# Attention chunk of a streaming encoder step: both halves of a level in one exp, one update and one product, copied two levels later from two PSUM banks

## The chip, the cores and the metric

One NeuronCore of a Trainium2 chip runs the whole program. The metric is the device time of one execution in microseconds (us). Engines: PE (TensorE), DVE (VectorE), ACT (ScalarE), POOL (GpSimd), SP (SyncE, which here issues DMAs).

## What is computed

One layer over 1152 token positions: 1024 of a prompt and 8 streams of 16 new tokens. A modulated input `h` (1024 channels) goes through a token mixer and then a gated MLP. The part that the change touches is the gated linear recurrence of the mixer (4 heads, 128 x 128 state per head):

```
b = cumsum(logf)                                   # per channel, over the tokens of a block
o_inter = (q * exp(b)) @ S
decay = exp(where(causal, b[t] - b[s], -inf))
A[t, s] = sum_k decay[t, s, k] * k[s, k] * q[t, k]
o = o_inter + A @ v
S_new = exp(b_last) * S + (k * exp(b_last - b)).T @ v
o = rmsnorm(o, a_norm) * silu(g)
```

Beside it runs a short convolution `y = b * conv3(c * v)` on 512 channels, whose inputs b, c and v are products of `h` with `w_in`.

## The kernel before

Tensors lie with channels on the 128 partitions and tokens along them. A projection tile (128 output channels, all 1152 tokens) is one `ws.product` (L157 to L172): the weight is split by POOL into two fp32r halves (`split`, L147), and for each of 3 token groups of 384 the PE makes three **runs** of 8 matmuls, 27 runs for three tiles. Behind each run a hook `between(run)` may put other matmuls. POOL splits the tile after the next one as soon as the last group of a tile is through: it reads and writes 128 x 1024 elements twice (L153, L155).

The prompt's 8 chunks of 128 tokens are worked off in 4 **turns** of 27 runs, two chunks each, while the same 27 runs compute one 128-channel block of c, v and b for the convolution (PSUM tile `p_ring`). Two turns are one round of a hardware loop. The 8 streams are one chunk of the stage before (`p_g`), with 4 levels instead of 7.

A chunk is done by levels, since decay differences cannot be taken over the whole chunk at once. At level l blocks of 2^l tokens are paired: `decay_in` (R) holds the running log decay from a block's start, `decay_out` (L) that to its end. Per level and chunk:

- ACT (`chunk_act`) takes exp of the right halves of R and of the left halves of L, 128 x 256 each (L723, L725);
- DVE (`chunk_dve`) extends L (L781) and R (L784) to the double block length, which is what the exps of the next level wait for, then multiplies exp by q (L788) and by k (L790);
- PE (`chunk_step`) makes 4 matmuls of 64 columns into `p_levels` (L852);
- DVE copies them by a mask into the attention matrix A (`take`, L770). At level l it takes the product of level l-1, so it waits in the middle of its own level for the PE; and the PE's matmuls of level l wait for that copy, since both halves of `p_levels` lie in one bank.

After the levels ACT takes exp of whole L and R (L732, L733), DVE makes the decayed k and q (L799, L801), PE transposes the decayed k (step "kd", L827), multiplies A with v and q with the state (step "o", L836 and L1199), makes the state update (step "state", L1203) and the norm's mean square (step "ms", L845); DVE updates the state (L1126) and writes the normed output over q (L805). Only then may the next chunk clear L (L751) and start its first exp.

The runs behind which the 12 steps of the two chunks stand are written by hand:

```python
FIRST = (0, 1, 2, 3, 5, 6, 7, 8, 9, 10, 11, 12)
SECOND = (13, 14, 15, 17, 18, 20, 21, 22, 23, 24, 25, 26)
names = ("in", *range(LEVELS), "kd", "o", "state", "ms")
```

The convolution's vector work is hung into the second chunk's levels by `conv_branch` (L1167): inputs at levels 0 to 2, a tap over 1024 tokens at each of levels 3 to 5, and at level 6 three taps over the 128 stream tokens (L246, L248) and two history copies (L1151, L1152). `b_out` (L1158, three times) ends the turn. In the first chunk ACT copies the three c groups out of PSUM (`c_out`, L1101) at levels 2, 4 and 6.

Of the kernel before, what the change touches and what calls it, by code (L numbers as in the profile page):

```python
# [20 lines left out]
P = 128  # L21
# [3 lines left out]
ALU = mybir.AluOpType  # L25
# [18 lines left out]
def build_trunk(nc, io):  # L44
# [5 lines left out]
    H = AW // P  # L50
# [135 lines left out]
    with top:  # L186
# [480 lines left out]
        R = sb(rec, "decay_in", [P, 2, HW])  # L667
        Kc = sb(rec, "k_chunk", [P, 2, HW])
        Vc = sb(rec, "v_chunk", [P, 2, HW])
        L = sb(rec, "decay_out", [P, HW])  # L670
        Er = sb(rec, "exp_in", [P, 2, HW // 2])
        El = sb(rec, "exp_out", [P, 2, HW // 2])
        Ql = sb(rec, "q_level", [P, 2, HW // 2])
        Kl = sb(rec, "k_level", [P, 2, HW])
        Qb = sb(rec, "q_decayed", [P, HW])
        Kd = sb(rec, "k_decayed", [P, HW])
# [7 lines left out]
        pl = pb(rec, "p_levels", [P, 2, HW // 2])  # L684
        pt = pb(rec, "p_tokens", [P, 512])
        po = pb(rec, "p_readout", [P, 512])
        px = pb(rec, "p_shared", [P, 512])
        a_norm = cols[:, o_an:o_an + 1]
# [11 lines left out]
        def load_chunk(sp, x, u, s, tok, tile):  # L700

            if tile is not None:
                hold(sp, x + "on", tile + 1)
                hold(sp, x + "state", tile * H + 1)
            for dst, n in ((Kc, 0), (R, 1), (Vc, 2)):
                sp.dma_start(heads(dst[:, s, :]), kfv_scratch[n, :, :, tok]).then_inc(sem(f"{x}in{s}"), 16)

        def chunk_in(eng, x, u, s):
            eng.wait_ge(sem(f"{x}in{s}"), u * 48 + 48)

        def chunk_act(act, x, u, s, levels, at_level):

            c = u * 2 + s
            r = R[:, s, :]
            chunk_in(act, x, u, s)
            for l in range(levels):
                if l == 0:
                    act.wait_ge(sem(x + "L0"), c + 1)
                else:
                    act.wait_ge(sem(x + "upd"), c * (2 * levels) + 2 * l)  # L720
                if l >= 2:
                    act.wait_ge(sem(x + "prod"), c * (2 * levels) + 2 * (l - 1))
# [8 lines left out]
            act.wait_ge(sem(x + "upd"), c * (2 * levels) + 2 * levels)  # L731
            act.activation(L[:, :], L[:, :], ACT.Exp).then_inc(sem(x + "exf"), 1)  # L732
            act.activation(r, r, ACT.Exp).then_inc(sem(x + "exf"), 1)  # L733
# [11 lines left out]
        def chunk_dve(dve, x, u, s, tok, levels, state_update, at_level):  # L745

            c = u * 2 + s
            L2, T1 = 2 * levels, levels + 1
            R_, K_, Q_ = R[:, s, :], Kc[:, s, :], Q[:, :, tok]
            dve.wait_ge(sem(x + "fin"), c * 2 + 1)  # L750
# [11 lines left out]
            def take(l):  # L762
# [7 lines left out]
                dve.copy_predicated(out, mask, pl[:, l % 2, :].rearrange("p (h n t) -> p h n t", h=H, t=hh)) \  # L770
                    .then_inc(sem(x + "taken"), 1)

            for l in range(levels):
                r, k, lo = blocks(R_, l), blocks(K_, l), blocks(L[:, :], l)
                q = Q_.rearrange("p h (n two t) -> p h n two t", two=2, t=1 << l)
                n, hh = HW >> (l + 1), 1 << l
                half = lambda ap: ap.rearrange("p (n t) -> p n t", t=hh)
                quad = lambda ap: ap.rearrange("p (h n t) -> p h n t", h=H, t=hh)
                dve.wait_ge(sem(x + "ex"), c * L2 + 2 * l + 2)

                dve.tensor_tensor(lo[:, :, 0, :], lo[:, :, 0, :], r[:, :, 1, hh - 1:hh].to_broadcast([P, n, hh]),  # L781
                                  ALU.add).then_inc(sem(x + "upd"), 1)
                dve.wait_ge(sem(x + "upd"), c * L2 + 2 * l + 1)
# [1045 lines left out]
```

## Time and profile before

| | |
|---|---|
| median of 3 runs | 2021.4 us (2020.13 to 2027.13) |
| profiled execution, span from its first to its last instruction | 2021.1 us |
| PE busy / weight loads | 1849.2 us (91%) / 1694.3 us (84%) |
| DVE busy | 871.4 us (43%) |
| POOL busy | 622.8 us (31%) |
| ACT busy | 404.4 us (20%) |
| mean granted TensorE clock | 0.962 of 2.4 GHz |
| chain that ended last | PE 40%, made of the MLP's products (p_up 27%, p_down 13%) |

The table is the page's own sum over the whole span. The stage with the prompt's chunks runs from the first `p_ring` product at 388.9 us to the first `p_mix` product at 711.6 us. In a timeline row the first two numbers are the start and the length, xN is the number of instructions merged, and square brackets give the idle time of that engine before the row and what ended it. `PE` rows are matmuls, whose ends are modelled; from start to start they are exact.

### The profile page before, as it was taken

The numbers are of one execution on the slowest core, as the hardware profiler recorded it, in microseconds if no ns is written. First come the engines' busy times: TensorE is split into PE (matmuls) and PEld (weight loads), VectorE is DVE, ScalarE is ACT, GpSimd is POOL, SyncE is SP. The second block draws the span as 40 slices with busy tenths as digits, with TensorE's granted clock in tenths as the row PEclk, the third lists the DMA queues.
The fourth block names the chain that finished last, engine by engine and source line by source line (L and its number), as shares of the span: only waits on it lengthen the run. The fifth ranks groups of instructions, "written<-read, shape, count | busy, mean of one in ns | idle before, by whom it ended". The sixth has DMA issues, their size and how long they took to land. (4 is left out here: it accounts for less than half of the span.)

```text
span 2021.1 us, 26109 instructions
## 1 busy us (share of the span) xinstructions
PE 1849.2 (91%) x9986; PEld 1694.3 (84%) x9986; DVE 871.4 (43%) x1103; ACT 404.4 (20%) x617; POOL 622.8 (31%) x297
## 2 busy tenths in 40 slices
PE   6499989888789899999988779999999999999996
PEld 2378779788778799999966679999999999999994
DVE  2511113465666620021143354554555564564556
ACT  5222221122222221110033311011111101101103
POOL 0412232111111123333324444333333432432424
PEclk9799998999998999999999989999999999999998
DMA  8153433301201011121121221101101101101204
GB/s 287 56 167 134 146 106 92 103 27 37 64 27 38 11 47 36 42 84 36 31 94 73 94 73 63 42 21 62 42 21 62 42 21 62 46 26 53 83 21 150
DMA packets 159277, 137.40 MB, mean 68 GB/s; under 512 B 4511, under 2 KB 143422, under 8 KB 159220
## 3 DMA queue, kind: packets, MB, share of 16 engines
q1 hardware_dynamic: 156142, 124.69, 19.8%
q10 hardware_dynamic: 3078, 11.95, 1.6%
q8 instruction: 36, 0.59, 0.1%
q14 instruction: 21, 0.17, 0.0%
HBM read 117.21 MB, written 19.41 MB: 68 GB/s over the span
## 5 line engine op out<-in xcount | busy, mean ns | idle before, releaser
L168 PE MATMUL p_up<-h,wup_halves 128*128 128x384 f32 x3168 | 553.0, 337 | 5.7 <-SPq L124 5.7
L168 PEld LDWEIGHTS p_up<-h,wup_halves 128*128 128x128 f32 x3168 | 551.4, 189 | 6.8 <-issue 6.0
L153 POOL TENSOR_TENSOR ws_halves<-ws_raw,ones 128x1024 fp32r<-128x1024 f32 (+1 forms) x60 | 102.2, 1703 | 738.7 <-PE p_ring L168 266.7
L1670 PE MATMUL p_down<-w_down_halves,mlp_hidden 128*128 128x512 f32 x1188 | 275.9, 393 | 6.4 <-DVE mlp_hidden L1752 3.4
L1670 PEld LDWEIGHTS p_down<-w_down_halves,mlp_hidden 128*128 128x128 f32 x1188 | 223.6, 189 | 56.1 <-DVE middle L1758 6.9
L168 PE MATMUL p_mix<-h,ws_halves 128*128 128x384 f32 x1152 | 206.1, 338 | 10.6 <-SPq L124 6.6
L168 PEld LDWEIGHTS p_mix<-h,ws_halves 128*128 128x128 f32 x1152 | 203.4, 191 | 11.7 <-issue 11.7
L168 PE MATMUL p_ring<-h,ws_halves 128*128 128x384 f32 x864 | 188.4, 365 | 7.9 <-SPq L124 5.2
L1758 DVE TENSOR_TENSOR middle<-middle,p_down 128x512 f32<-128x512 f32 x198 | 135.5, 687 | 121.4 <-PE p_down L1670 118.2
L168 PE MATMUL p_proj<-h,ws_halves 128*128 128x384 f32 x864 | 155.5, 339 | 24.1 <-SPq L533 24.1
L168 PEld LDWEIGHTS p_proj<-h,ws_halves 128*128 128x128 f32 x864 | 152.0, 191 | 28.5 <-SPq L533 24.2
L153 POOL TENSOR_TENSOR wup_halves<-wup_raw,ones 128x1024 fp32r<-128x1024 f32 x44 | 83.4, 1894 | 294.4 <-PE p_up L168 294.4
L168 PEld LDWEIGHTS p_ring<-h,ws_halves 128*128 128x128 f32 x864 | 158.3, 202 | 11.9 <-issue 6.3
L155 POOL TENSOR_TENSOR ws_halves<-ws_raw,ws_halves 128x1024 fp32r<-128x1024 f32 (+1 forms) x60 | 127.7, 2129 | 4.7
L155 POOL TENSOR_TENSOR wup_halves<-wup_raw,wup_halves 128x1024 fp32r<-128x1024 f32 x44 | 109.8, 2496 | 3.5
L246 DVE TENSOR_SCALAR gate_conv<-gate_in,q 128x1024 f32<-128x1024 f32 x22 | 39.2, 1784 | 149.0 <-ACT q L1699 149.0
L1639 POOL TENSOR_TENSOR w_down_halves<-w_down_raw,ones 128x2048 fp32r<-128x2048 f32 x11 | 40.7, 3703 | 201.3 <-PE p_down L1670 201.3
L168 PE MATMUL p_mix<-branch,ws_halves 128*128 128x384 f32 x576 | 102.4, 334 | 0.0
L168 PEld LDWEIGHTS p_mix<-branch,ws_halves 128*128 128x128 f32 x576 | 100.1, 188 | 0.0
L852 PEld LDWEIGHTS p_levels<-q_level,k_level 128*128 128x128 f32 x480 | 66.1, 206 | 39.5 <-DVE attention L770 22.9
L852 PE MATMUL p_levels<-q_level,k_level 128*128 128x64 f32 x480 | 67.2, 287 | 33.5 <-DVE attention L770 19.1
L1510 PE MATMUL p_m<-w_o_halves,h 128*128 128x512 f32 x384 | 94.5, 406 | 0.0
(216 smaller groups left out, 1833.7 us busy)
## 6 DMA issues: line engine op xcount, KB each, us to landing
wup_raw<-w_up SPq DMA_DIRECT2D x44, 512.0 KB, 3.9
w_ada_chunk<-w_ada SPq DMA_DIRECT2D x16, 1024.0 KB, 5.3
ws_raw<-w_in SPq DMA_DIRECT2D x28, 512.0 KB, 6.5
w_down_raw<-w_down SPq DMA_DIRECT2D x11, 1024.0 KB, 6.1
w_ada_halves<-w_ada SPq DMA_DIRECT2D x4, 2048.0 KB, 10.8
ws_raw<-w_bgate SPq DMA_DIRECT2D x16, 512.0 KB, 3.9
k_logf_v_scratch<-middle ACTq DMA_DIRECT2D x12, 576.0 KB, 2.9
x_after_mixer_scratch<-x_tile_mid SPq DMA_DIRECT2D x9, 512.0 KB, 2.6
```

The source lines that it names most:

```text
L153: pool.tensor_tensor(hi, raw, ones[:, 0:1].to_broadcast([P, k * P]), ALU.mult).then_inc(sem(self.name + "_hi"), 1)
L155: pool.tensor_tensor(lo, raw, f32(hi), ALU.subtract).then_inc(sem(self.name + "_lo"), 1)
L168: last = pe.matmul(out[:, 0:G], self.halves[:, s, a, kt * P:(kt + 1) * P], moving[:, b, kt, g * G:(g + 1) * G], start=(j == 0 and kt == 0) ...
L246: link(dve.tensor_scalar(out, tap, w[0], None, ALU.mult))
L852: last = pe.matmul(pl[:, l % 2, hd * P // 2:(hd + 1) * P // 2], head(Kl[:, l % 2, :], hd), Ql[:, l % 2, hd * P // 2:(hd + 1) * P // 2], st ...
L1510: last = pe.matmul(pm[:, s, half, :], z_slot(s)[:, a, k, :], wo[:, b, k, half * HALF:(half + 1) * HALF], start=(j == 0 and k == 0), stop=( ...
L1639: pool.tensor_tensor(hi, wd_raw[:, :, :], ones[:, 0:1].unsqueeze(1).to_broadcast([P, 2, D]), ALU.mult).then_inc(sem("wd_hi"), 1)
L1670: last = pe.matmul(pdn[:, half, :], ff[:, a, f, t * P:(t + 1) * P], wd[:, b, f, half * HALF:(half + 1) * HALF], start=(j == 0 and f == 0), ...
L1758: dve.tensor_tensor(part, part, pdn[:, n % 2, :], ALU.add).then_inc(sem("down_free"), 1)
```

## The change

R and L become one tensor `decays` of three parts (two of R, one of L); k and q of a chunk lie side by side in `k_q_chunk`, so q is now copied from its tensor by a fourth DMA per chunk. With that the two halves of a level are one access pattern of two blocks at a fixed distance (`pair_view`): one exp of 128 x 512, one update, one product. The even levels' products go to `p_levels`, the odd ones' to the first half of `p_tokens`, which also takes the transposes of v and of the decayed k. `take` is two levels behind instead of one; the last two copies stand after the decayed product. The steps' runs are new, the convolution's inputs are at levels 1 to 3, its taps over the prompt at 4 to 6, and what stood at level 6 follows after the second chunk's output. The matmuls of a level read q in its double-length layout, with a stride.

```diff
-        for dst, n in ((Kc, 0), (R, 1), (Vc, 2)):
-                sp.dma_start(heads(dst[:, s, :]), kfv_scratch[n, :, :, tok]).then_inc(sem(f"{x}in{s}"), 16)
+            for dst, src in ((KQ[:, s, 0, :], kfv_scratch[0, :, :, tok]), (RL[:, s, :], kfv_scratch[1, :, :, tok]),
+                             (KQ[:, s, 1, :], Q[:, :, tok]), (Vc[:, s, :], kfv_scratch[2, :, :, tok])):
+                sp.dma_start(heads(dst), src).then_inc(sem(f"{x}in{s}"), 16)
...
+        def decays_of(s, l):
+            hh, at_l, at_r = 1 << l, 2 * HW, s * HW
+            n = HW >> (l + 1)
+            moved = pair_view(RL[:, :, :], at_l, at_r - at_l + hh, [[2 * hh, n], [1, hh]])
+            ends = pair_view(RL[:, :, :], at_r + 2 * hh - 1, -hh, [[2 * hh, n], [0, hh]])
+            return moved, ends
...
-                act.activation(Er[:, l % 2, :].rearrange("p (n t) -> p n t", t=1 << l),
-                               blocks(r, l)[:, :, 1, :], ACT.Exp).then_inc(sem(x + "ex"), 1)
-                act.activation(El[:, l % 2, :].rearrange("p (n t) -> p n t", t=1 << l),
-                               blocks(L[:, :], l)[:, :, 0, :], ACT.Exp).then_inc(sem(x + "ex"), 1)
-                if l == 1:
+                act.activation(E[:, l % 2].rearrange("p a (n t) -> p a n t", t=1 << l), decays_of(s, l)[0], ACT.Exp) \
+                    .then_inc(sem(x + "ex"), 1)
+                if l == 0:
                     act.wait_ge(sem(x + "vT"), c + 1)
                     act.activation(vt[:, :], pt[:, :], ACT.Copy).then_inc(sem(x + "vt"), 1)
                 at_level(l)
-            act.activation(L[:, :], L[:, :], ACT.Exp).then_inc(sem(x + "exf"), 1)
-            act.activation(r, r, ACT.Exp).then_inc(sem(x + "exf"), 1)
+            act.activation(whole_decays(s), whole_decays(s), ACT.Exp).then_inc(sem(x + "exf"), 1)
...
             for l in range(levels):
+                moved, ends = decays_of(s, l)
+                dve.wait_ge(sem(x + "ex"), c * levels + l + 1)
+                dve.tensor_tensor(moved, moved, ends, ALU.add).then_inc(sem(x + "upd"), 1)
                 if l >= 2:
                     dve.wait_ge(sem(x + "lev"), c * levels + (l - 1))
+                dve.tensor_tensor(level_of(KQl[:, :, :, :], (l % 2) * 2 * HW, l),
+                                  E[:, l % 2].rearrange("p a (n t) -> p a n t", t=1 << l),
+                                  level_of(KQ[:, :, :, :], s * 2 * HW, l), ALU.mult).then_inc(sem(x + "prod"), 1)
-                if l == 0:
+                if l == 1:
                     take_diagonal()
-                else:
-                    take(l - 1)
+                elif l >= 2:
+                    take(l - 2)
                 at_level(l)
-            dve.wait_ge(sem(x + "exf"), c * 2 + 1)
-            dve.tensor_tensor(Kd[:, :], L[:, :], K_, ALU.mult).then_inc(sem(x + "fin"), 1)
-            dve.wait_ge(sem(x + "exf"), c * 2 + 2)
-            dve.tensor_tensor(heads(Qb[:, :]), heads(R_), Q_, ALU.mult).then_inc(sem(x + "fin"), 1)
+            dve.wait_ge(sem(x + "exf"), c + 1)
+            dve.tensor_tensor(KQd[:, :, :], whole_decays(s), KQ[:, s], ALU.mult).then_inc(sem(x + "fin"), 1)
+            take(levels - 2)
             take(levels - 1)
...
             elif step == "kd":
-                pe.wait_ge(sem(x + "fin"), c * 2 + 2)
-                pe.wait_ge(sem(x + "vt"), c + 1)
+                pe.wait_ge(sem(x + "fin"), c + 2)
+                pe.wait_ge(sem(x + "taken"), c * T1 + (T1 + (1 if levels % 2 == 0 else 0)))
...
-                    last = pe.matmul(pl[:, l % 2, hd * P // 2:(hd + 1) * P // 2], head(Kl[:, l % 2, :], hd),
-                                     Ql[:, l % 2, hd * P // 2:(hd + 1) * P // 2], start=True, stop=True)
+                    q = blocks(head(KQl[:, l % 2, 1, :], hd), l)[:, :, 1, :]
+                    last = pe.matmul(pl[l % 2][:, hd * P // 2:(hd + 1) * P // 2].rearrange("p (n t) -> p n t", t=1 << l),
+                                     head(KQl[:, l % 2, 0, :], hd), q, start=True, stop=True)
...
                         def conv_branch(l):
                             if l == 0:
                                 history_in()
-                            elif l == 1:
-                                conv_in(0)
-                                conv_in(1)
-                            elif l == 2:
-                                conv_in(2)
-                            elif l < LEVELS - 1:
-                                conv[l - 3]()
+                            elif l <= NG:
+                                conv_in(l - 1)
                             else:
-                                for step in conv[3:]:
-                                    step()
-                                histories()
+                                conv[l - NG - 1]()
...
                         chunk_dve(dve, "p_", j, 1, bass.ds(j * (2 * P) + P, P), LEVELS, state(1), conv_branch)
+                        for step in conv[3:]:
+                            step()
+                        histories()
                         b_out()
...
-                    FIRST = (0, 1, 2, 3, 5, 6, 7, 8, 9, 10, 11, 12)
-                    SECOND = (13, 14, 15, 17, 18, 20, 21, 22, 23, 24, 25, 26)
+                    FIRST = (0, 1, 2, 3, 4, 5, 6, 7, 9, 10, 10, 11)
+                    SECOND = (12, 13, 14, 15, 17, 18, 20, 21, 23, 24, 24, 25)
```

How the instructions move. DVE, second chunk of a turn, from the last level's products to the first `b_out`, before:

```order
L788 TENSOR_TENSOR q_level<-exp_in,q 128x256
L790 TENSOR_TENSOR k_level<-exp_out,k_chunk 128x4x64
...
L770 COPY_PREDICATED attention<-level_masks,p_levels 128x8x32
L246 TENSOR_SCALAR conv_out<-conv_in_samples,conv_taps 128x128
...
L1152 TENSOR_SCALAR new_conv<-conv_in 128x2
L41 REGISTER_ALU
L799 TENSOR_TENSOR k_decayed<-decay_out,k_chunk 128x512
...
L1126 SCALAR_TENSOR_TENSOR state<-state,decay_in,p_shared 128x128 x4
L805 SCALAR_TENSOR_TENSOR q<-p_readout,param_cols,k_decayed 128x4x128
...
L1158 TENSOR_TENSOR middle<-p_ring,conv_out 128x384
```

And with the change:

```order
L796 TENSOR_TENSOR k_q_level<-exp_decays,k_q_chunk 128x2x4x64
...
L248 SCALAR_TENSOR_TENSOR conv_out<-conv_in,conv_taps,conv_out 128x1024
L41 REGISTER_ALU
L805 TENSOR_TENSOR k_q_decayed<-decays,k_q_chunk 128x1024
...
L1137 SCALAR_TENSOR_TENSOR state<-state,decays,p_shared 128x128 x4
L810 ISA
L810 SCALAR_TENSOR_TENSOR q<-p_readout,param_cols,k_q_decayed 128x4x128
L246 TENSOR_SCALAR conv_out<-conv_in_samples,conv_taps 128x128
...
L1163 TENSOR_SCALAR new_conv<-conv_in 128x2
...
L1169 TENSOR_TENSOR middle<-p_ring,conv_out 128x384
```

The three stream taps and the two history copies (L246 to L1163) have moved from ahead of the decayed products to between the chunk's output (L810) and `b_out` (L1169).

PE, end of a turn's first chunk, before:

```order
L168 MATMUL p_ring<-h,ws_halves 128x384 x8
L848 REGISTER_ALU
L850 REGISTER_ALU
L852 MATMUL p_levels<-q_level,k_level 128x64 x4
L162 REGISTER_ALU
L168 MATMUL p_ring<-h,ws_halves 128x384 x8
L824 ISA
L827 MATMUL p_tokens<-ident,k_decayed 128x128 x4
L168 MATMUL p_ring<-h,ws_halves 128x384 x8
```

And with the change:

```order
L863 MATMUL p_levels<-k_q_level 128x64 x4
L168 MATMUL p_ring<-h,ws_halves 128x384 x8
L162 REGISTER_ALU
L168 MATMUL p_ring<-h,ws_halves 128x384 x8
L829 REGISTER_ALU
L830 REGISTER_ALU
L832 MATMUL p_tokens<-ident,k_q_decayed 128x128 x4
L168 MATMUL p_ring<-h,ws_halves 128x384 x8
```

The last level now stands one run earlier, so two runs instead of one lie between it and the transposes of the decayed k, with no attention work between those two.

## Rows read from the trace of the kernel before

**Rows 1.** Stretch: us, busy (x) of PE, PEld, DVE, ACT, POOL, clock, DMA
```profile
388.90:711.60 322.70, 270.58 (x1648) 255.31 (x1648) 196.46 (x420) 80.43 (x182) 52.63 (x24) 0.93 0.15 40
```

**Rows 2.** Waits of PE, 380 to 720 us: us in total, times, longest
```profile
PE p_levels L852 <- DVE attention L770: 19.1, 12, 3.5
PE p_levels L852 <- DVE k_level L790: 14.4, 7, 3.6
```

**Rows 3.** Timeline of PE where nothing is waited for, first chunk
```profile
409.90 1.00 PE L852 MATMUL p_levels<-q_level,k_level 128*128 128x64 f32 x8
410.71 1.63 PE L168 MATMUL p_ring<-h,ws_halves 128*128 128x384 f32 x8
412.18 1.00 PE L852 MATMUL p_levels<-q_level,k_level 128*128 128x64 f32 x8
```

**Rows 4.** Timelines of POOL and DVE, second chunk, behind a tile's last run
```profile
440.19 1.89 POOL L153 TENSOR_TENSOR ws_halves<-ws_raw,ones 128x1024 fp32r<-128x1024 f32 x1 [20.81 <-PE p_ring L168]
442.16 2.40 POOL L155 TENSOR_TENSOR ws_halves<-ws_raw,ws_halves 128x1024 fp32r<-128x1024 f32 x1
...
441.02 1.34 DVE L781 TENSOR_TENSOR decay_out<-decay_out,decay_in 128x256 f32<-128x256 f32 x1
442.40 2.45 DVE L784 TENSOR_TENSOR decay_in<-decay_in 128x256 f32<-128x256 f32 x1
```

**Rows 5.** Timelines of POOL, PE and DVE, end of the first turn
```profile
466.15 1.90 POOL L153 TENSOR_TENSOR ws_halves<-ws_raw,ones 128x1024 fp32r<-128x1024 f32 x1 [21.59 <-PE p_ring L168]
...
465.90 1.11 PE L845 MATMUL p_shared<-q_decayed,ones 128*128 128x512 f32 x2
...
474.72 1.97 PE L852 MATMUL p_levels<-q_level,k_level 128*128 128x64 f32 x8 [3.55 <-DVE k_level L790]
...
468.44 0.75 DVE L805 SCALAR_TENSOR_TENSOR q<-p_readout,param_cols,k_decayed 128x512 f32 x1 [2.61 <-ACT k_decayed L743]
469.11 0.55 DVE L1158 TENSOR_TENSOR middle<-p_ring,conv_out 128x384 f32 x1
...
470.88 0.56 DVE L1158 TENSOR_TENSOR middle<-p_ring,conv_out 128x384 f32 x1 [0.33 <-DVE middle L1158]
```

**Rows 6.** Timeline of DVE, level 6 of the second chunk to its last copy
```profile
456.05 0.28 DVE L246 TENSOR_SCALAR conv_out<-conv_in_samples,conv_taps 128x128 f32<-128x128 f32 x1
...
457.57 0.17 DVE L1152 TENSOR_SCALAR new_conv<-conv_in 128x2 f32 x1
...
458.38 0.68 DVE L801 TENSOR_TENSOR q_decayed<-decay_in,q 128x512 f32<-128x512 f32 x1
458.98 0.44 DVE L770 COPY_PREDICATED attention<-level_masks,p_levels 128x256 f32<-128x256 uint32 x1
```

**Rows 7.** Timelines of POOL, ACT and PE, end of the first chunk
```profile
414.70 1.89 POOL L153 TENSOR_TENSOR ws_halves<-ws_raw,ones 128x1024 fp32r<-128x1024 f32 x1 [26.53 <-PE p_ring L168]
...
414.66 0.49 ACT L1101 ACTIVATE conv_out<-p_ring 128x384 f32<-128x384 f32 x1 [3.83 <-PE p_ring L168]
415.34 0.63 ACT L732 ACTIVATE decay_out<-decay_out 128x512 f32<-128x512 f32 x1 [0.19 <-ACT conv_out L1101]
...
417.20 0.66 PE L827 MATMUL p_tokens<-ident,k_decayed 128*128 128x128 f32 x4 [0.29 <-DVE k_decayed L799]
...
420.52 0.46 PE L836 MATMUL p_readout<-attention,v_tokens 128*128 128x128 f32 x2 [1.26 <-DVE attention L770]
```

**Rows 8.** Groups of instructions, same stage: count, busy us, mean ns, idle before
```profile
L723 ACT ACTIVATE exp_in<-decay_in 128x256 f32<-128x256 f32 x56 | 23.6, 422 | 109.6 <-DVE decay_in L784 83.0 <-DVE decay_out L751 21.3 <-DMA v_chunk<-k_logf_v_scratch 5.2
...
L790 DVE TENSOR_TENSOR k_level<-exp_out,k_chunk 128x256 f32<-128x256 f32 x56 | 23.4, 418 | 0.0
```

**Rows 9.** Timeline of PE, first level of the second chunk
```profile
432.40 1.10 PE L852 MATMUL p_levels<-q_level,k_level 128*128 128x64 f32 x8 [1.08 <-DVE k_level L790]
```

**Rows 10.** Stretch behind the turn's end, columns as in rows 1
```profile
474.70:480.60 5.90, 5.88 (x24) 5.88 (x24) 4.08 (x10) 2.40 (x7) 0.00 (x0) 0.50 0.63 159
```

**Rows 11.** Timeline of SP, first chunk's loads
```profile
390.37 0.63 SPq L706 DMA_DIRECT2D v_chunk<-k_logf_v_scratch  x1
```

More of the change, by code:

```diff
@@ L747, in chunk_dve @@
             c = u * 2 + s
-            L2, T1 = 2 * levels, levels + 1
-            R_, K_, Q_ = R[:, s, :], Kc[:, s, :], Q[:, :, tok]
-            dve.wait_ge(sem(x + "fin"), c * 2 + 1)
+            T1 = levels + 1
+            Q_ = Q[:, :, tok]
+            dve.wait_ge(sem(x + "fin"), c + 1)
             dve.memset(L[:, :], 0.0).then_inc(sem(x + "L0"), 1)
@@ L776, in chunk_dve @@
[L776 to L783, printed above, removed]
@@ L806, in chunk_dve, with chunk_step @@
                 .then_inc(sem(x + "on"), 1)
-        def chunk_step(pe, x, u, s, tok, levels, step, inter, state_product):
+        def chunk_step(pe, x, u, s, levels, step, inter, state_product):
             c = u * 2 + s
@@ L820, in chunk_step @@
                 for hd in range(H):
-                    last = pe.matmul(head(px, hd), head(Kc[:, s, :], hd), Q[:, hd, tok], start=True, stop=True)
+                    last = pe.matmul(head(px, hd), head(KQ[:, s, 0, :], hd), head(KQ[:, s, 1, :], hd), start=True, stop=True)
                 last.then_inc(sem(x + "diag"), 1)
             elif step == "kd":
-                pe.wait_ge(sem(x + "fin"), c * 2 + 2)
-                pe.wait_ge(sem(x + "vt"), c + 1)
+                pe.wait_ge(sem(x + "fin"), c + 2)
+                pe.wait_ge(sem(x + "taken"), c * T1 + (T1 + (1 if levels % 2 == 0 else 0)))
                 for hd in range(H):
@@ L1191, in _ @@
                 def _(pe):
-                    FIRST = (0, 1, 2, 3, 5, 6, 7, 8, 9, 10, 11, 12)
-                    SECOND = (13, 14, 15, 17, 18, 20, 21, 22, 23, 24, 25, 26)
+                    FIRST = (0, 1, 2, 3, 4, 5, 6, 7, 9, 10, 10, 11)
+                    SECOND = (12, 13, 14, 15, 17, 18, 20, 21, 23, 24, 24, 25)
                     names = ("in", *range(LEVELS), "kd", "o", "state", "ms")
-                    steps = {run: (c, step) for c, runs in enumerate((FIRST, SECOND)) for run, step in zip(runs, names)}
+                    steps = {}
+                    for c, runs in enumerate((FIRST, SECOND)):
+                        for run, step in zip(runs, names):
+                            steps.setdefault(run, []).append((c, step))
                     def inter(hd):
@@ L1210, in between @@
                             def between(run):
-                                c, step = steps.get(n * 9 + run, (0, None))
-                                if step is not None:
-                                    tok = bass.ds(i * (4 * P) + (jj * 2 + c) * P, P)
-                                    chunk_step(pe, "p_", i * 2 + jj, c, tok, LEVELS, step, inter, state_product)
+                                for c, step in steps.get(n * 9 + run, ()):
+                                    chunk_step(pe, "p_", i * 2 + jj, c, LEVELS, step, inter, state_product)
                             ws.product(pe, *slot(i, q), KD, h,
```

69 lines of the change are left out of this document (35 added, 34 removed).

## The prediction, made before the changed kernel was run

> **What bounds the kernel now.** I read busy time by stage first. In the stage of the prompt's chunks the PE is busy for 270.6 of 322.7 us at a granted clock of 0.93 [rows 1]; the change touches only this stage and, lightly, the one before. The view of waits then says what fills the rest: the PE's level products wait 19.1 us for DVE's masked copies (12 times) and 14.4 us for DVE's products (7 times) [rows 2]. DVE is busy for only 196 us [rows 1], so it is late, not full. Where nothing is late, a run and a level take 2.28 us together (409.90 to 412.18), a run alone about 1.4 (1.47 to the start of the next product) [rows 3]. Last I read where the long waits sit. There are seven of about 3.5 us: four in the second chunk, behind the second tile's last run, and three at a turn's end; the longest in each view is 3.5 and 3.6 us [rows 2].
>
> **What makes the middle wait.** The reader should see two engines taking turns [rows 4]: DVE's update L781 starts at 441.02 while POOL's split runs until 442.08, and ends at 442.36; the next update starts at 442.40 and takes 2.45 us instead of 0.42 [rows 8], ending 0.29 us behind POOL's second operation (444.56). A DVE operation with two SBUF inputs is held until the POOL operation is over. The output multiplication L805, which reads PSUM, starts at 468.44 inside a split as well and takes 0.75 us, and the first L1158 its 0.55 [rows 5]: they are not held. So what matters is which DVE operations stand in the 4.3 us behind each tile's last run.
>
> **The turn's end, 3 times.** Let M be the start of "ms". Now the last run lies ahead of it: output from M+2.5 to M+3.3, three L1158 from M+3.2 to M+5.5, next level product at M+8.8 (474.72-465.90), of which 3.55 are waited for; POOL splits from M+0.25 [rows 5]. After the change "ms" stands one run earlier, so POOL starts at about M+2.5 (0.25, a run of 1.4, and 0.9 for "ms", an estimate from its row of 1.11 that overlaps the next) and has its operations until M+4.4 and, M+4.5 on, 6.8. Behind the output DVE now has the stream taps and history copies, 1.7 us when free (456.05 to 457.74) [rows 6]. They read SBUF alone. The first tap waits for POOL's first operation, until M+4.6; the second for the second one (which the tap has put off a little), until M+7.2; the third tap and the copies end at M+8.2. From the first L1158 to the level product it is 5.6 us now [rows 5]; the merged exp, update and product save about 0.35 of it (two 0.42 against 0.63, twice two 0.42 against 0.68 [rows 6 to 8]). The level product comes at M+13.5. The turn is longer by 13.5 - 8.8 - 1.4 (the run that now lies inside) = 3.3 us. Three times: **+10**.
>
> **The stage's end.** The next stage waits for DVE's last L1158: M+5.5 now, M+8.2+2.3 = M+10.5 then; 10.5 - 5.5 - 1.4 = **+3.6**.
>
> **First chunk, 4 times.** Let R be POOL's start (414.70). "kd" comes at R+2.5 and "o" at R+5.8 after a wait of 1.26 for the last copy [rows 7]. Then: ACT's third c copy ends at R+0.45, as now; one exp of 128x1024 follows, 1.05 us by the slope from 0.42 at 256 [rows 8] to 0.63 at 512 elements [rows 7], so DVE starts at R+1.6, inside POOL's first operation. The merged product of 1024 is 1.2 alone (slope 0.42 to 0.68); held, it ends at R+1.9+1.05 = R+2.95. "kd" now waits for the copy of level 5 too (0.44 [rows 6]): R+3.4. "o" follows 2.1 later without a wait, at R+5.5, but a level product that now lies in this stretch (0.9) has gone ahead of it: +0.5 net. And level 5 gets a wait that it hadn't: it stands one run earlier than before, while ACT's second c copy still waits for its run; copy 0.49, exp 0.63, update 0.6, product 0.7, masked copy 0.44 and some 0.4 of handovers are 3.2 against the PE's 2.28: +0.9. Together 4 x 1.4 = **+5.6**.
>
> **Second chunk, 4 times.** What the change is good at. Of the 12 waits for a copy the four long ones take 14; the other eight take 5.1, and 0.3 more each when taken between weight loads, since matmul ends are modelled: 7.5 us go. The wait ahead of level 0 (1.08 [rows 9]) loses 0.35 as above: 1.4. But level 2 waits anew: from level 0's product on DVE has about 5.5 us (setup 1.05, update, product and diagonal copy 1.85, a convolution input 0.7, update, product and copy 1.9) against 2 x 2.28: +0.9, so 3.8 back. The long wait stays: the split starts behind the same run, and level 4's update and product are held as L781 and L784 are now. Sum **-5.1**.
>
> **Small terms.** A fourth load per chunk: 0.63 in SP's queue [rows 11], hidden but for the first chunk, **+0.65**. If its landing were hidden too, 0. The exps, now 56 of 512 elements, lie in DVE's shadow. The stream chunk: its PE has no wait for DVE at levels now; 0. PE's level products now read q with a stride: no row shows such a read. Below: 0, since a level is 8 weight loads and 64 columns are the smaller part; above: 0.35 on each of 56, +20, if the columns cost double and showed in full. I take 0. For merged operations with short inner runs the rows give 0.61 to 0.68 per 512; I take that, but keep double at the two lowest levels as an end (+10).
>
> **Clock.** Behind the wait at the turn's end the granted clock is 0.50, the level of 1.2 GHz, for the 5.9 us from 474.70 on [rows 10]: 3 us lost. No row tells whether a wait twice as long makes that stretch longer; more long waits (the one ahead of "kd") may bring new ones. Between 0 and half of that stretch's loss, 1.5 us, for each of the 8 chunks, I take **+2** in all.
>
> Sum: 10 + 3.6 + 5.6 - 5.1 + 0.65 + 2 = 16.8. The profiled execution has a span of 2021.1 us, the median of the runs is 2021.4: **2038 us**.
>
> **Two rules beside this.** The Trainium skill (VectorE: DVE Perf Modes, "The TRN2 errata") has a fixed price per instruction, 151 cycles at 0.96 GHz for an fp32 `tensor_tensor`: a merge would save 0.157 us. The rows agree for operations that stand alone (2 x 0.42 - 0.68); by that rule alone, 112 merges save 17.6 us and the time would be 2003.8. The Trainium skill (SBUF - State Buffer, "SBUF: two separate sides") lets a split also hold one-input operations in the fast mode, such as the first tap; no row of this stage shows that, and the second tap has two inputs anyway.
>
> **Rivals.** (1) The merges pay in full: DVE's operations mostly stand alone behind a semaphore, so each of 56 x 2 pairs saves 2 x 0.42 - 0.68 = 0.16 us of a path that DVE sets, and decoupled copies let DVE run ahead of the splits: -18, **2003.5**. It decides if DVE gets two levels ahead by the mid split. Against it: DVE waits there for the third convolution input, which comes with the very run that starts POOL. Chance 0.11. (2) The tail is not held by POOL, or finds a gap: the turn's end is then 1.7 - 0.35 - 1.4 = 0, the stage's end +0.3, and 5.6 - 5.1 + 0.65 + 1 stay: **2024**. For it: taps are short. Against: rows 4. Chance 0.14. (3) Strided reads or short runs cost what I set to 0, +10 to +20 on top, and the PE's levels become the bound: **2050**. Chance 0.15. The forecast itself: 0.60.
>
> **Range and chances.** Less than 0.5% (10 us) can't be told from no change here. Rival 1 is faster (0.11), rival 2 and a thin edge of the forecast same (0.15), the rest slower (0.74). The range leaves out rival 1 and the upper part of rival 3: 2018 to 2050.
>
> **What would show it.** Right: at each turn's end a DVE row of a stream tap of 2 us or more beside POOL's split, and a PE wait of about 7 us ahead of level 0; the mid wait still near 3.5; a wait above 2 us ahead of "kd" in first chunks; no waits ahead of levels 1 and 6 of the second. Wrong: taps of 0.3 us at the turn's end (rival 2), mid waits under 1 us (rival 1), a run and a level apart by more than 2.28 us where nothing waits (rival 3).

## The result and the profile after

| | before | changed |
|---|---|---|
| median | 2022.5 us (8 runs) | 2036.7 us (8 runs, 2030.2 to 2040.9) |
| profiled span | 2021.1 us | 2035.4 us |
| first `p_ring` to first `p_mix` product | 322.7 us | 335.1 us |

The ratio is 1.0062, 95% interval [1.0046, 1.0078]: slower by some 12.5 us, where 2038 was forecast (the two medians lie 14.2 apart). Of the 14.3 us between the spans 12.4 arise in this stage; 3.9 lie before it, in a part that differs from run to run (its end lies between 386.7 and 392.8 us in the kernels below), and 2.0 are given back behind it. So the stage's length is the sharper measure, and it is compared from here on.

The stage in the changed kernel, columns as in [rows 1]:

```profile
392.80:727.90 335.10, 271.61 (x1649) 257.85 (x1649) 185.83 (x300) 74.52 (x118) 55.81 (x24) 0.91 0.17 45
```

DVE has 120 instructions fewer than in [rows 1] and is busy for 10.6 us less, and the stage is longer. The waits of PE in it (total us, times, longest), against [rows 2]:

```profile
PE p_levels L863 <- DVE k_q_level L796: 23.7, 7, 7.1
PE p_levels L863 <- DVE attention L786: 13.5, 4, 3.4
PE p_mix L168 <- SPq L124: 10.3, 1, 10.3
PE p_tokens L832 <- DVE attention L786: 8.3, 4, 2.1
PE p_ring L168 <- SPq L124: 5.2, 1, 5.2
PE p_tokens L822 <- DMA v_chunk<-k_logf_v_scratch: 3.9, 1, 3.9
PE p_tokens L863 <- DVE attention L786: 1.9, 4, 0.5
```

The twelve waits for a copy have shrunk to four long ones (13.5 us) and four short ones. The waits for a product grew from 14.4 to 23.7 us, and the transposes of "kd" wait for 8.3 us instead of 1.2. The first turn's end shows where. DVE, POOL and PE, timelines of the changed kernel:

```profile
472.11 0.75 DVE L810 SCALAR_TENSOR_TENSOR q<-p_readout,param_cols,k_q_decayed 128x512 f32 x1 [2.72 <-ACT k_q_decayed L759]
472.78 1.26 DVE L246 TENSOR_SCALAR conv_out<-conv_in_samples,conv_taps 128x128 f32<-128x128 f32 x1
474.07 2.87 DVE L248 SCALAR_TENSOR_TENSOR conv_out<-conv_in_samples,conv_taps,conv_out 128x128 f32<-128x128 f32 x2
...
477.83 0.56 DVE L1169 TENSOR_TENSOR middle<-p_ring,conv_out 128x384 f32 x1 [0.26 <-DVE new_conv L1163]
```

```profile
472.06 1.89 POOL L153 TENSOR_TENSOR ws_halves<-ws_raw,ones 128x1024 fp32r<-128x1024 f32 x1 [22.12 <-PE p_ring L168]
474.03 2.37 POOL L155 TENSOR_TENSOR ws_halves<-ws_raw,ws_halves 128x1024 fp32r<-128x1024 f32 x1
```

```profile
469.46 1.11 PE L851 MATMUL p_shared<-k_q_decayed,ones 128*128 128x512 f32 x2
...
483.17 1.97 PE L863 MATMUL p_levels<-k_q_level 128*128 128x64 f32 x8 [7.05 <-DVE k_q_level L796]
```

A tap over 128 tokens that takes 0.28 us alone [rows 6] takes 1.26 beside POOL's first operation, and two more take 2.87 beside the second. The first of three output products starts 5.7 us behind L810 (472.11 to 477.83); in [rows 5] it was 0.67 us behind L805. From the start of "ms" to the next level product it is 13.7 us, where it was 8.8.

### The profile page after: what moved, and what is told of

It reads as the page before. It is cut to its first block and busy times, and to the rows that moved or that the text cites. A ratio compares the mean times of both kernels' runs of the same rounds, so it can differ in the third digit from the quotient of the medians.

```text
span 2035.4 us, 25693 instructions
## 1 busy us (share of the span) xinstructions
PE 1851.6 (91%) x9986; PEld 1696.3 (83%) x9986; DVE 858.5 (42%) x974; ACT 397.8 (20%) x548; POOL 626.7 (31%) x297
## 5 line engine op out<-in xcount | busy, mean ns | idle before, releaser
L168 PE MATMUL p_mix<-h,ws_halves 128*128 128x384 f32 x1152 | 205.2, 337 | 13.2 <-SPq L124 10.3
L246 DVE TENSOR_SCALAR gate_conv<-gate_in,q 128x1024 f32<-128x1024 f32 x22 | 39.2, 1784 | 148.7 <-ACT q L1707 148.7
L1518 PEld LDWEIGHTS p_m<-w_o_halves,h 128*128 128x128 f32 x384 | 73.8, 194 | 17.7
L1713 ACT ACTIVATE mlp_hidden<-gate_conv 128x1152 fp32r<-128x1152 f32 x22 | 25.7, 1170 | 315.3 <-PE p_down L1678 266.5
```

Source lines behind the costliest of these rows:

```text
L168: last = pe.matmul(out[:, 0:G], self.halves[:, s, a, kt * P:(kt + 1) * P], moving[:, b, kt, g * G:(g + 1) * G], start=(j == 0 and kt == 0) ...
L246: link(dve.tensor_scalar(out, tap, w[0], None, ALU.mult))
L1518: last = pe.matmul(pm[:, s, half, :], z_slot(s)[:, a, k, :], wo[:, b, k, half * HALF:(half + 1) * HALF], start=(j == 0 and k == 0), stop=( ...
L1713: act.activation(ff[:, 0, f, :], y[:, :], ACT.Copy).then_inc(sem("ff_hi"), 1)
```

## The experiments

Every kernel was compared with the kernel before on the same chip, but the rows come from three chips, so that small differences between rows are read from the ratios and the stage. The stage column is the length of this stage in the profiled execution (before: 322.7, changed: 335.1). The fourth row, of 1990.1 us, is the base of the last five.

| kernel | median us | ratio to before, 95% | stage us |
|---|---|---|---|
| change, tail in a gap | 2013.2 | 0.9946 [0.9925, 0.9966] | 311.3 |
| before, tail at the end | 2037.8 | 1.0065 [1.0046, 1.0084] | 338.1 |
| change, old runs | 2003.7 | 0.9898 [0.9876, 0.9920] | 308.2 |
| change, old runs, tail in a gap | 1990.1 | 0.9828 [0.9807, 0.9848] | 289.4 |
| change, short splits | 2006.6 | 0.9925 [0.9904, 0.9946] | 305.2 |
| before, short splits | 1992.5 | 0.9847 [0.9826, 0.9868] | 295.9 |
| before, new runs | 2039.5 | 1.0079 [1.0059, 1.0099] | 339.8 |
| the 1990 kernel, short splits | 1986.7 | 0.9819 [0.9802, 0.9835] | 283.0 |
| the 1990 kernel, copies one level later | 1990.9 | 0.9838 [0.9823, 0.9854] | 291.4 |
| the 1990 kernel, halves apart again | 2019.7 | 0.9980 [0.9966, 0.9993] | 318.0 |
| the 1990 kernel, only products apart | 1998.5 | 0.9871 [0.9846, 0.9895] | 299.1 |
| the 1990 kernel, other runs | 1960.3 | 0.9687 [0.9662, 0.9713] | 259.7 |

**Where the tail stands.** In the changed kernel the five operations go to where DVE waits for the state product:

```diff
+                                if s == 1:
+                                    for step in conv[3:]:
+                                        step()
+                                    histories()
                                 dve.wait_ge(sem("p_st"), j * 2 + (s + 1))
...
-                        for step in conv[3:]:
-                            step()
-                        histories()
                         b_out()
```

> The changed kernel, with its five tail operations (three stream taps, two history copies) taken from behind the second chunk's output and put ahead of the second chunk's state update, where DVE is idle while it waits for PE's state product. Theory A (a split of POOL holds the two-input taps, and they stand ahead of the three output products): the turn's end falls from 13.7 us (start of ms to the next level product) to about 10, the stage's end by about 3.5, the taps take 0.3 us or less each, and because DVE also starts its next chunk earlier the whole is about 2013 us, at or below the kernel before (2022.5). Rival B (what costs is the merged operations, their strided reads, the fourth load or the clock, and the tail only fills a wait that would be there anyway): the time stays within 5 us of the changed kernel's 2036.7.

2013.2 us, as theory A has it. From "ms" (469.29) to the level product (477.95) it is 8.7 us, and the waits for a product fall from 23.7 to 8.2 us, the stage's end from 10.3 to 6.4; the mid waits (13.5) and those ahead of "kd" (8.3) stay. Rival B falls: the tail's place alone costs the change 24 us of the stage.

The opposite edit puts the same five behind the second chunk's output in the kernel before:

```diff
-                            else:
-                                for step in conv[3:]:
-                                    step()
-                                histories()
...
+                        for step in conv[3:]:
+                            step()
+                        histories()
                         b_out()
```

> The kernel before, with nothing changed but the place of the five tail operations: behind the second chunk's output, as in the change. Theory A: in the kernel before, the runs stand later, so the output ends at M+3.3 us, inside POOL's split; the two-input taps and then the first output product are put off by up to 4.5 us, each of the three turn's ends with a split behind it and the stage's end grow by 2.5 to 4 us: 2032 to 2036 us, some 10 to 13 above before. Rival C (the hold needs the new positions of the runs, where the split's start meets the taps; without them the taps cost their 1.7 us alone or are hidden): 2022 to 2026 us.

2037.8 us, 2 above the upper end that A gave. At the first turn's end the one-input tap is held until POOL's second operation is over (466.85 + 2.37 = 469.22), and the two-input taps then run freely:

```profile
467.84 1.47 DVE L246 TENSOR_SCALAR conv_out<-conv_in_samples,conv_taps 128x128 f32<-128x128 f32 x1
469.34 0.74 DVE L248 SCALAR_TENSOR_TENSOR conv_out<-conv_in_samples,conv_taps,conv_out 128x128 f32<-128x128 f32 x2
...
470.97 0.56 DVE L1158 TENSOR_TENSOR middle<-p_ring,conv_out 128x384 f32 x1 [0.25 <-DVE new_conv L1152]
```

From "ms" (464.63) to the level product (476.59) it is 12.0 us, 3.1 more than before. Rival C falls: the hold needs no new runs, though these make it longer.

**The runs.** The changed kernel with the two tables of before:

```diff
-                    FIRST = (0, 1, 2, 3, 4, 5, 6, 7, 9, 10, 10, 11)
-                    SECOND = (12, 13, 14, 15, 17, 18, 20, 21, 23, 24, 24, 25)
+                    FIRST = (0, 1, 2, 3, 5, 6, 7, 8, 9, 10, 11, 12)
+                    SECOND = (13, 14, 15, 17, 18, 20, 21, 22, 23, 24, 25, 26)
```

> The changed kernel with the two tables of runs of the kernel before. Everything else of the change stays: merged operations, copies two levels later, two banks, the fourth load, the strided reads, the tail behind the output. Theory A extended (the merges and the later copies are a gain, and the new runs are what loses it: they put two steps at once in places and ms one run earlier, so the split and the tail meet and the first chunk waits ahead of kd): about 2006 us, 16 below the kernel before. Rival B (merged operations or strided reads or the tail cost more than they save; the new runs were chosen to fit them and going back makes it worse): 2037 us or more. Rival D (the runs are indifferent): 2030 to 2040 us.

2003.7 us: B and D fall. The four mid waits are gone: PE's level products wait 1.6 us for copies in all, and still 18.5 us for DVE's products, 6.4 at most, since the tail is where it was. In the change, the level held by the mid split is level 4, and PE reaches it behind run 18, the first run after the split has started (445.30). DVE and PE of the changed kernel:

```profile
446.13 1.61 DVE L793 TENSOR_TENSOR decays<-decays 128x512 f32<-128x512 f32 x1
447.67 2.83 DVE L796 TENSOR_TENSOR k_q_level<-exp_decays,k_q_chunk 128x512 f32<-128x512 f32 x1
450.42 0.42 DVE L786 COPY_PREDICATED attention<-level_masks,p_levels 128x256 f32<-128x256 uint32 x1
...
445.87 1.64 PE L168 MATMUL p_ring<-h,ws_halves 128*128 128x384 f32 x8
450.89 0.48 PE L863 MATMUL p_levels<-k_q_level 128*128 128x64 f32 x1 [3.38 <-DVE attention L786]
```

With the old tables level 4 stands behind run 20. PE reaches it without a wait in this view (447.57 in the first turn), though an operation is held there as well (shown below for the kernel of 1990 us).

And the kernel before with the tables of the change (the diff read backwards, with the list of steps per run that the change has):

> The kernel before with nothing changed but the two tables of runs, which are those of the change. Theory A: the new runs alone lose, by DVE being later against runs that come sooner (ms and with it the split one run earlier relative to the chain, one run less between the chunks): about 2038 us, +16 above the kernel before, so the tables cost the change some 30 us in one setting and 16 in the other. Rival D (the tables are only bad beside the tail at the end): within 5 us of 2022.

2039.5 us. Its stage is 17.1 us longer. PE's waits for copies grow from 19.1 us [rows 2] to 33.9, the longest of them, the mid one, from 3.5 to 5.8, and "kd" waits for 4.8 us instead of 1.2:

```profile
PE p_levels L852 <- DVE attention L770: 33.9, 16, 5.8
PE p_levels L852 <- DVE k_level L790: 12.7, 7, 4.1
...
PE p_tokens L827 <- DVE k_decayed L799: 4.8, 4, 1.2
```

So each of the two placements costs 15 to 17 us of the stage by itself in the kernel before, and 24 and 27 when it alone is taken back in the change. Both edits together:

> The changed kernel with both edits: the old tables of runs, and the five tail operations ahead of the second chunk's state update. Theory A: both losses go, and what is left is the merged operations and the later copies: about 1990 us, 32 below the kernel before, with waits of PE for DVE of less than 15 us in the stage where the kernel before has 33.5. Rival B (merging itself doesn't pay): not below 2015 us.

1990.1 us. The waits for products and copies of levels are 12.1 us (10.5 and 1.6), where before had 33.5. With those ahead of "kd" (5.6) PE waits 17.7 us for DVE, against 39.8 before with "kd" and "o".

**POOL's splits.** In both kernels the splits of this stage were cut short:

```diff
-        def split(self, pool, u, s, k):
+        def split(self, pool, u, s, k, few=False):
...
+            if few:
+                raw, hi, lo, k = raw[:, 0:P], hi[:, 0:P], lo[:, 0:P], 1
...
-                            ws.split(pool, *slot(i, q), KD)
+                            ws.split(pool, *slot(i, q), KD, few=True)
```

> The changed kernel, where POOL's split of the convolution's weights in this stage works on 128 of the 1024 columns (it leaves out the rest of these weights' splitting, so part of the products read old halves; the PE's and DVE's work is the same). POOL's two operations of about 1.9 and 2.4 us shrink to some 0.3 each. Theory A (holds of DVE by POOL make the mid-chunk wait and the turn's end): the mid waits of about 3.7 us and most of the 7.4 us at a turn's end go, some 38 us of hold in the whole: about 1998 us. Rival B (DVE's own chain is too long, POOL only happens to run beside it): within 5 us of 2036.7.

> The kernel before with the same shortened splits (it leaves out the same part of the weights' splitting). Theory A: its four mid waits (3.5 us) and three turn's ends (3.55 us) go or shrink: about 1996 us. That is within some 5 us of the changed kernel with short splits: without holds the change gives no more than it costs. Rival E (the change carries a cost of its own besides the holds): before with short splits is at least 10 us below the changed one with short splits. Rival B: within 5 us of 2022.5.

2006.6 and 1992.5 us. Rival B falls in both: the holds are worth 26.8 us of the stage before and 29.9 in the change. In the kernel before 16.4 of it are waits of PE for DVE, and about 10 are busy time of PE, whose mean clock in the stage goes from 0.93 to 0.95. Theory A was 8.6 us too low for the change, and rival E holds: without holds the change is 14.0 us slower than the kernel before. PE's waits in the change with short splits say where:

```profile
PE p_levels L865 <- DVE k_q_level L798: 14.2, 7, 4.0
PE p_tokens L834 <- DVE attention L788: 8.2, 4, 2.0
```

The mid waits are gone (1.2 us are left of 13.5), the turn's end keeps 4.0 us, and the four waits ahead of "kd" are untouched. They are no hold. The new runs put the transposes where DVE has not yet made its last copies; with the old runs 1.2 of the 2.1 us are left in each first chunk, and that rest was not taken apart. In the kernel before with short splits the turn's end keeps 3.6 us as well:

```profile
PE p_levels L854 <- DVE k_level L792: 14.6, 7, 3.6
PE p_levels L854 <- DVE attention L772: 8.8, 12, 1.2
```

So of the seven long waits of [rows 2] the four mid ones were made by POOL and the three at the turn's end were not. With the better placement:

> The version of 1990 us (merged operations, old runs, tail in the gap) with the shortened splits (it leaves out the rest of the weights' splitting in this stage). Theory A: about 7 us of the wait ahead of the mid levels and at the turn's end are still POOL's hold: 1983 us. The change then is 9 or 10 us below the kernel before with short splits (1992.5), where with its own tables and tail it was 14 above it. Rival: 1990, POOL is out of the path already.

1986.7 us, between the two theories: POOL still costs 6.4 us of the stage. The medians differ by 3.4, the ratios by only 1.8, and their intervals overlap. Against before with short splits it is 5.8 us faster.

**What pays.** In the kernel of 1990 us, `take` moved back by one level:

```diff
-                if l == 1:
+                if l == 0:
                     take_diagonal()
-                elif l >= 2:
-                    take(l - 2)
+                else:
+                    take(l - 1)
...
-            take(levels - 2)
             take(levels - 1)
```

> The version of 1990 us with the masked copies one level later instead of two (the two banks stay, so PE needs no copy between neighbouring levels). Theory A: DVE waits in the middle of a level for PE's product, but PE has its second bank, and only some 2 or 3 us are lost: 1992 to 1994. Rival F (the distance of two levels is what pays, since it takes DVE's wait for PE out of the chain): 2005 or more.

1990.9: no difference in the time that is clear of the noise, 2.0 us in the stage, as theory A has it. Rival F falls. Then the three merges of a level undone, in the same layout:

```diff
-                dve.tensor_tensor(moved, moved, ends, ALU.add).then_inc(sem(x + "upd"), 1)
+                dve.tensor_tensor(lo[:, :, 0, :], lo[:, :, 0, :], r[:, :, 1, hh - 1:hh].to_broadcast([P, n, hh]),
+                                  ALU.add).then_inc(sem(x + "upd"), 1)
+                dve.wait_ge(sem(x + "upd"), c * (2 * levels) + 2 * l + 1)
+                dve.tensor_tensor(r[:, :, 1, :], r[:, :, 1, :], r[:, :, 0, hh - 1:hh].to_broadcast([P, n, hh]),
+                                  ALU.add).then_inc(sem(x + "upd"), 1)
...
+                for a in (1, 0):
+                    dve.tensor_tensor(blocks(KQl[:, l % 2, a, :], l)[:, :, a, :],
+                                      E[:, l % 2, a].rearrange("p (n t) -> p n t", t=1 << l),
+                                      blocks(KQ[:, s, a, :], l)[:, :, a, :], ALU.mult).then_inc(sem(x + "prod"), 1)
```

> The version of 1990 us with the levels' exp, update and product taken apart again into two of 128x256 each (layout, banks, copies two levels later, tables and tail stay; the decayed product stays merged). Theory G (the merges pay, because where DVE and ACT are late their chain of exp, update, exp is what PE waits for, in all 56 levels' neighbourhood): about 2015 us, 25 above. Rival F (banks and late copies give most of the gain, merging saves a few us in the shadow): 1990 to 1997 us.

2019.7 us: 29.6 above (up to 3.2 of it is the loop's jump back, below), so merging is the part of the change that pays, once the placement lets it. PE waits 18.7 us more for products and copies of levels, and is busy for 11.2 us more, at a mean clock of 0.91 instead of 0.96. The middle of the second chunk shows how. Behind a tile's last run, with halves (DVE, and POOL's split that starts at 442.08):

```profile
441.02 0.60 DVE L1163 TENSOR_TENSOR conv_in<-p_ring,conv_out 128x384 f32<-128x384 f32 x1
441.75 0.43 DVE L794 TENSOR_TENSOR decays<-decays 128x256 f32<-128x256 f32 x1
442.20 2.05 DVE L797 TENSOR_TENSOR decays<-decays 128x256 f32<-128x256 f32 x1
444.18 2.90 DVE L802 TENSOR_TENSOR k_q_level<-exp_decays,k_q_chunk 128x256 f32<-128x256 f32 x2
447.00 0.71 DVE L787 COPY_PREDICATED attention<-level_masks,p_tokens 128x256 f32<-128x256 uint32 x1
447.51 0.45 DVE L1166 TENSOR_TENSOR conv_in<-p_ring,conv_out 128x256 f32<-128x256 f32 x1
```

and merged (the split starts at 441.99):

```profile
441.10 0.69 DVE L793 TENSOR_TENSOR decays<-decays 128x512 f32<-128x512 f32 x1
441.71 0.68 DVE L796 TENSOR_TENSOR k_q_level<-exp_decays,k_q_chunk 128x512 f32<-128x512 f32 x1
442.32 0.73 DVE L786 COPY_PREDICATED attention<-level_masks,p_tokens 128x256 f32<-128x256 uint32 x1
442.83 0.47 DVE L1159 TENSOR_TENSOR conv_in<-p_ring,conv_out 128x256 f32<-128x256 f32 x1
443.33 0.29 DVE L1160 TENSOR_TENSOR conv_in_samples<-p_ring,conv_out 128x128 f32<-128x128 f32 x1
443.75 0.95 DVE L793 TENSOR_TENSOR decays<-decays 128x512 f32<-128x512 f32 x1
444.62 2.86 DVE L796 TENSOR_TENSOR k_q_level<-exp_decays,k_q_chunk 128x512 f32<-128x512 f32 x1
447.41 0.42 DVE L786 COPY_PREDICATED attention<-level_masks,p_levels 128x256 f32<-128x256 uint32 x1
```

Merged, update and product are started before the split; the copy and the convolution input, which read PSUM and are not held, run beside POOL's first operation; and the operations held (0.95 and 2.86 us) are those of the next level, level 4, which PE reaches two runs later. PE has the copy that it needs for level 3 at 443.05 instead of 447.7, and the four waits of 3.5 us (13.9 in all) are gone; 1.6 us of shorter ones are left. In between stands the kernel with the products alone taken apart:

> The version of 1990 us (its tables, its tail) with only the levels' products taken apart into two of 128x256; exp and update stay merged. Theory G (the gain of merging comes by a step: with one more SBUF operation per level DVE reaches the split one operation later, and the mid wait of about 3.5 us with its half-clock stretch comes back four times): about 2005 to 2010 us, over half of the 29 us that all three cost. Rival H (merging pays in proportion to the operations saved, 0.16 us on each of 56 levels at most for the products, on a path only where DVE is late): 1990 to 1999 us.

1998.5 us, 8.4 above, at the edge of what rival H allows. Its mid wait is not one number: PE's weight loads show 1.2 us in three turns and 3.55 in the second. In the first, its two half products start at 442.05, just ahead of POOL's 442.17; in the second they start at 514.33, just behind POOL's 514.17:

```profile
442.05 2.45 DVE L797 TENSOR_TENSOR k_q_level<-exp_decays,k_q_chunk 128x256 f32<-128x256 f32 x2
...
514.33 4.59 DVE L797 TENSOR_TENSOR k_q_level<-exp_decays,k_q_chunk 128x256 f32<-128x256 f32 x2
```

The first pair ends at 444.50, behind POOL's first operation (444.22), the second at 518.92, behind POOL's second one (518.64). So the gain comes by steps, but one operation more per level is right at the edge of the step: G's mechanism shows and its size does not. The merges of exp and update were not taken apart by themselves.

**What is left.** With the kernel of 1990 us as the base, only the tables changed:

```diff
-                    FIRST = (0, 1, 2, 3, 5, 6, 7, 8, 9, 10, 11, 12)
-                    SECOND = (13, 14, 15, 17, 18, 20, 21, 22, 23, 24, 25, 26)
+                    FIRST = (0, 3, 3, 5, 5, 6, 8, 8, 10, 10, 10, 11)
+                    SECOND = (13, 15, 15, 18, 19, 20, 21, 23, 24, 24, 24, 25)
```

> The version of 1990 us with other tables of runs, FIRST 0 3 3 5 5 6 8 8 10 10 10 11, SECOND 13 15 15 18 19 20 21 23 24 24 24 25: a step that would come too early for DVE stands later, where two of them go behind one run, and no level stands right behind the third convolution block's split. If what is left is PE reaching steps before DVE and ACT (34 us of waits in the stage of that version), it should fall to 10 or 15 us and the time to 1960 to 1970. Rival: waits only move to neighbouring steps, since DVE's chain per chunk is the bound: 1985 to 1995.

1960.3 us, the best of all: 62 below before, 76 below the change. The rival falls. These are all of PE's waits that are left; none is for DVE. The first is the stage's end, where the next stage waits for all engines and POOL's last split is the last to end (646.92; DVE's last output at 645.65). The second stands ahead of the stage's first product:

```profile
PE p_mix L168 <- SPq L124: 6.4, 1, 6.4
PE p_ring L168 <- SPq L124: 5.2, 1, 5.2
PE p_tokens L822 <- DMA v_chunk<-k_logf_v_scratch: 3.6, 1, 3.6
PE p_ring L168 <- issue: 1.2, 1, 1.2
```

and in the row of the stage PE's clock is 0.98, while DVE is as busy (169.3 us) as in the kernel of 1990:

```profile
389.20:648.90 259.70, 248.49 (x1648) 240.06 (x1649) 169.26 (x300) 74.92 (x118) 56.33 (x24) 0.98 0.21 58
```

DVE is still held by the mid split here (its product takes 2.87 us at 438.25). The PE's step in that time (439.22) is for a level that is already multiplied, and the held level's step stands at 441.51, where between weight loads 0.16 us are waited for.

## Why the prediction was right

The side and the size held, and the main mechanism, DVE's operations held by POOL's splits at the turn's end and in the middle, is shown by the edits. That 2038 met the median of 2036.7 so closely is in part luck: the terms add up to 16.8, and the stage grew by 12.4, with errors on both sides; the base of 2021.4 was a median of 3 runs, and 8 runs gave 2022.5. Term by term, in us of the stage, measured from weight load to weight load:

| term | forecast | measured |
|---|---|---|
| turn's end | 3 x 3.3 = +10 | 3.5, 0.0, 3.5 = +7 |
| stage's end | +3.6 | +3.7 |
| first chunk | 4 x 1.4 = +5.6 | +4.1 |
| second chunk | -5.1 | -7.0 |
| fourth load | +0.65 | +0.8 |
| clock | +2 | +4 (what is left of 12.4) |

**Turn's end.** 13.7 us against the 13.5 forecast: the first tap is held to M+4.6 and the tail ends at M+8.1, for 8.2 (M is 469.46). The rows that were named as a sign are there. What failed is "three times": at the second one, where the hardware loop jumps back, "ms" to the level product went from 12.7 to only 14.1 us, since the jump got cheaper (below). The tail's 3.3 us were paid there too. The rule of the Trainium skill (SBUF - State Buffer, "SBUF: two separate sides") that a one-input operation in the fast mode is held as well could not be seen in the rows before. Now the trace agrees: the tap L246 took 1.26 and 1.47 us beside a split.

**First chunk.** The wait ahead of "kd" came (8.3 in four), the one ahead of level 5 is 0.5 by the view of waits and 0.8 by weight loads (0.9 forecast), and "o" no longer waits. "kd" came at R+3.4, as summed. By weight loads "kd" and level 5 wait for 3.2 us, where "kd" and "o" waited for 2.2: 1.0 us each instead of 1.4, since the wait ahead of "o" that went was 1.6 us, where the sum had 1.26. The merged product of 1024 took 1.25 us, beside POOL too.

**Second chunk.** The long wait stayed (13.5 us, four times), for the reason given: DVE waits for the last convolution input behind the run that starts POOL. Measured between weight loads, the waits ahead of levels 1 and 6 (1.4 and 0.5) went altogether, level 0's shrank by only 0.2, the mid one by 0.1, and level 2's new wait is 0.4, not 0.9: 1.7 each instead of 1.3.

**Rivals.** Rival 1 (merges pay in full) was said to be decided by DVE's lead at the mid split. DVE does wait there for the third convolution input, as was held against it (1.58 us ahead of 445.26). But with the old runs DVE gets no further either: level 3 goes ahead of the split and level 4 is held. What decides is which level is held and where PE's step for it stands. With the old runs that is two runs further on, and then the merges pay 29.6 us, far more than the operations' own time: back to back two half products took 0.67 us from start to start, one merged product takes 0.61. What pays is on which side of a split an operation falls. By the fixed price per instruction of the Trainium skill (VectorE: DVE Perf Modes, "The TRN2 errata") 112 merges would give 17.6; the runs show no such gain in the change and a larger one beside the old runs. Rival 2 is what the first experiment made of the kernel, and its 2024 was too high (2013.2): it still counted the tail's free 1.7 us at each turn's end, which cost nothing in the gap (8.7 us instead of 10.2), and it gave the shorter waits no gain in clock. Of the 23.8 us of the stage 15.5 are waits for a product and 3.9 the stage's end; 4.4 are busy time of PE, whose clock was higher. Rival 3 fell: level products that read with a stride keep 2.28 us for a run and a level (410.69 to 412.97).

**Clock.** The one term that was much too small, +2 against +4. Behind the mid wait of 3.8 us before there was a stretch of 3.4 us at the level of 1.2 GHz (446.5 on); in the change, behind a wait of 3.7, it is 6.8 us, with PE busy in 6.4 of 6.9:

```profile
450.40:457.30 6.90, 6.41 (x23) 6.41 (x24) 6.65 (x11) 1.69 (x2) 0.00 (x0) 0.51 0.01 2
```

All four mid stretches are twice as long, which would be 6.8 us (half of 4 x 3.4) if PE were busy throughout. Some of it comes back: the wait of 0.5 ahead of level 6 is gone, and at the turn's end the stretch did not grow though its wait doubled, and lies more within that wait: from the level product on PE ran at 0.50 for 5.9 us [rows 10], now until 488.0, 4.8 us. Why the mid stretches doubled was not tried by itself, and the cause stays open.

## What to carry to other kernels

Where VectorE and GpSimd share a path, don't count VectorE's operations but ask which of them start beside a GpSimd operation: in these traces one that reads PSUM ran on (0.75 us), one that reads SBUF alone was put off to the other's end (2.45 instead of 0.42). Then ask where TensorE's step for the held operation stands. A merge then pays by steps, and the place of five small operations or of a step by one run can outweigh it. So after a merge place the steps anew and measure parts singly: here the two placements hid a gain of some 30 us.

## What was not expected

The hardware loop's jump back. DVE before, at the turn's end where the loop jumps:

```profile
553.65 0.48 DVE L751 MEMSET decay_out<- 128x512 f32 x1 [4.29 <-issue]
```

and with the change:

```profile
562.73 0.48 DVE L767 MEMSET decays<- 128x512 f32 x1 [0.83 <-DVE middle L1169]
```

The idle time there was 4.0 to 5.8 us in all five kernels that make update and product in two operations each per level (412 to 420 DVE instructions in the stage), and 0.83 us in all nine with 356 or fewer. PE's own idle time there shows no such split: 2.7 us before, 1.3 in the change, 3.0 in the kernel of 1990 us. The number of instructions in the loop may be what counts; that was not tried by itself.

The hold also goes the other way. Beside merged operations POOL's split takes 2.17 and 2.71 us in the kernel of 1990 us, instead of 1.89 and 2.40 [rows 4]. Beside the merged product of 1024 its second operation takes 3.24 us in the change (at 422.78).
